# Own rows of the last mixer picked by GpSimd, and own tiles dealt among feature and value tiles

**Profiler page.** The page is one execution under the profiler, slowest core; times in us unless marked ns, Lnnn a source line. Parts: engine busy times, 40 slices in busy tenths (PEclk is TensorE's granted clock), DMA queues, the critical chain, the costliest instruction groups (busy, mean ns, idle before and its releaser), DMA issues.

```text
span 962.3 us, 16055 instructions; the slowest of 8 cores (955.8 to 962.3 us)
## 1 busy us (share of the span) xinstructions
PE 798.1 (83%) x6466; PEld 710.8 (74%) x6466; DVE 697.7 (73%) x1200; ACT 481.3 (50%) x818; POOL 108.3 (11%) x113
## 2 busy tenths in 40 slices
PE   4999999999999998999999999999989978500000
PEld 3877699999999998768899999999987644200000
DVE  3695468887788889955448878888867761487687
ACT  4565457665555767975647655555645250100000
POOL 0000000000000016200000000000000010078770
PEclk9999999999999999998999999999999976855555
DMA  8562255556565564252056556555563396179994
GB/s 268 183 195 89 78 172 169 193 179 196 179 192 180 174 193 137 89 167 74 1 153 214 192 181 192 182 194 179 178 217 111 108 293 222 61 230 332 318 338 183
DMA packets 48313, 172.84 MB, mean 180 GB/s; under 512 B 5520, under 2 KB 6928, under 8 KB 47984
## 3 DMA queue, kind: packets, MB, share of 16 engines
q1 hardware_dynamic: 36672, 129.93, 41.4%
q0 software_dynamic: 10800, 39.33, 12.3%
q10 hardware_dynamic: 768, 2.57, 1.1%
HBM read 170.62 MB, written 0.13 MB: 177 GB/s over the span
## 4 chain that ended last, share of the span: by engine, by line
PE 72%; DVE 11%; POOL 8%; issue 4%; DMA 3%; ACT 2%; POOLq 0%; DVEq 0%; SPq 0%; ACTq 0%
PE ps L568 10%; PE ps L570 10%; PE ps L569 10%; POOL arena L1806 8%; PE ps L598 6%; PE ps L596 6%; PE ps L597 6%; PE ps L615 4%; PE ps L806 2%; DMA arena<-peer_v,ids 2%; DMA ring<-stream 2%; DVE ring_lo L553 1%; PE ps L1054 1%; PE ps L1305 1%; PE ps L954 1%
## 5 line engine op out<-in xcount | busy, mean ns | idle before, releaser
L568 PE MATMUL ps<-ffn_x_hi,ffn_hi 128*128 128x256 f32 x672 | 188.6, 281 | 0.0
L570 PE MATMUL ps<-ffn_x_hi,ring_lo 128*128 128x256 f32 x672 | 188.3, 280 | 0.0
L569 PE MATMUL ps<-ffn_x_lo,ffn_hi 128*128 128x256 f32 x672 | 187.2, 279 | 0.0
L553 DVE TENSOR_TENSOR ring_lo<-ring,ffn_hi 128x1024 fp32r<-128x1024 f32 x132 | 160.2, 1217 | 3.3 <-ACT ffn_hi L546 3.1
L546 ACT ACTIVATE ffn_hi<-ring 128x1024 fp32r<-128x1024 f32 x132 | 138.9, 1055 | 35.9 <-PE ps L598 29.9
L568 PEld LDWEIGHTS ps<-ffn_x_hi,ffn_hi 128*128 128x128 f32 x672 | 126.0, 188 | 0.1
L569 PEld LDWEIGHTS ps<-ffn_x_lo,ffn_hi 128*128 128x128 f32 x672 | 126.0, 187 | 0.0
L570 PEld LDWEIGHTS ps<-ffn_x_hi,ring_lo 128*128 128x128 f32 x672 | 125.8, 187 | 0.0
L1331 PE MATMUL ps<-xT,cst 128*32 128x256 f32 x16 | 1.9, 634 | 120.0 <-DVE xT L2550 120.0
L598 PE MATMUL ps<-hT_hi,ring_lo 128*128 128x256 f32 x352 | 98.9, 281 | 0.0
L597 PE MATMUL ps<-hT_lo,ffn_hi 128*128 128x256 f32 x352 | 98.6, 280 | 0.0
(11 more groups left out here) (568 smaller groups left out, 2010.9 us busy)
## 6 DMA issues: line engine op xcount, KB each, us to landing
ring<-stream SPq DMA_DIRECT2D x241, 512.0 KB, 3.4
arena<-stream POOLq DMA_DIRECT2D x8, 512.0 KB, 10.2
prm<-params SPq DMA_DIRECT2D x1, 1060.0 KB, 14.9
xT<-x_in ACTq DMA_DIRECT2D x2, 512.0 KB, 9.0
arena<-keys ACTq DMA_DIRECT2D x1, 1024.0 KB, 8.9
early<-stream POOLq DMA_DIRECT2D x2, 512.0 KB, 15.4
cst<-consts SPq DMA_DIRECT2D x1, 969.0 KB, 17.9
arena<-arena SPq DMA_DIRECT2D x4, 128.0 KB, 2.4
```

Source lines behind the costliest of these rows:

```text
L553: nc.vector.tensor_tensor(ring_lo[:, n % RING, :], ring[:, n % RING, :], W_HI[name][tile % HI].bitcast(F32), ALU.subtract).then_inc(lo_ok, 1)
L568: nc.tensor.matmul(ps[:, bank, 0:width], w_hi[:, c, :], x_hi[:, c, :], start=(c == 0), stop=False)
L569: nc.tensor.matmul(ps[:, bank, 0:width], w_hi[:, c, :], x_lo[:, c, :], start=False, stop=False)
L570: last = nc.tensor.matmul(ps[:, bank, 0:width], w_lo[:, c, :], x_hi[:, c, :], start=False, stop=(c == KC - 1))
```

**Starting point.**

| what | value |
|---|---|
| median of 3 runs | 967.58 us (964.58 to 970.33) |
| the profiled execution | 964.21 us, span 962.3 us |
| spans of the 8 cores | 955.8 to 962.3 us |
| TensorE busy | 798.1 us (83%) |
| VectorE busy | 697.7 us (73%) |
| ScalarE busy | 481.3 us (50%) |
| GpSimd busy | 108.3 us (11%) |
| DMA | 172.84 MB, mean 180 GB/s |

**Computes.**

```python
h_res = concatenate([meta, x])                 # 16 meta rows + 256 rows
z = _rmsnorm(h_res, norm_mix) @ w_in
mq, mk, mv, mo, mi, mf, fq, fk, fv, ff = split(z)
mq, mk = silu(causal_dwconv(concat(mq, mk)))   # 4 taps
y_m = _mlstm(mq, mk, mv, mo, mi + b_i, mf + b_f, gain)
y_f = _forgetting_attention(fq, fk, fv, ff + b_ff, g_q, g_k)
h_res = h_res + concat(y_m, y_f) @ w_out       # meta rows dropped
h_res = h_res + _peer(_rmsnorm(h_res, g), w_query, sub_keys, u_emb, v_emb)
# _peer: queries, top 16 of product keys, gather rows of u_emb and v_emb
```

**Change tried.** The tiles of the last mixer stand in the stream in the order `MIX_ORDER`: q, fq and og tiles among the feature (`in0` to `in7`) and value (`in8` to `in15`) tiles. GpSimd picks the own rows from the raw residual `xT`, and VectorE multiplies them by the norm factor later. The gates take the raw residual too, with the gain put into their weights. The 16 meta rows of the value product are computed as four column strips side by side. Key norms are summed directly for the score layout, and their factor is applied to the scores. The steps of the own rows run in `between`, behind each half of a value tile. The products with the values go through three row segments in the outer loop and heads in the inner one. Five tiles of the expert queries are loaded early and six when the last value tile is done (before: four early, seven when the output gate's tiles were done). Output tiles come in the order 4 to 7, 0 to 3, expert query chunks in the order 3 to 7, 0 to 2.

```diff
-AHEAD = AHEAD_FREE + AHEAD_SPLIT
+AHEAD_FREE, AHEAD_LATE = 5, 6
+AHEAD = AHEAD_FREE + AHEAD_LATE
+MIX_ORDER = ("in0 in1 in2 in3 in4 q0 q1 in5 q2 q3 in6 fq0 fq1 in7 fq2 fq3 "
+             "in8 og0 in9 og1 in10 og2 in11 og3 in12 in13 in14 in15").split()
+OUT_ORDER = (4, 5, 6, 7, 0, 1, 2, 3)
+PEER_ORDER = (3, 4, 5, 6, 7, 0, 1, 2)
...
     add("nsa_raw", 4), add("nsa_rot_k", 4), add("nsa_q", 8), add("nsa_v", 2), add("cmp", 2), add("nsa_v_late", 2), add("cmp_late", 6)
     add("nsa_o", 8)
     add("ffn1", 3 * FT)
-    add("mix_k", 4), add("mix_fk", 4), add("mix_v", 8), add("mix_q", 4), add("mix_fq", 4), add("mix_og", 4)
-    add("mix_o", 8)
+    add("mix", len(MIX_ORDER)), add("mix_o", 8)
...
+            def own_q(k):
+                w = own_tile(f"q{k}")
+                for c in range(2):
+                    for h in range(2):
+                        last = nc.tensor.matmul(q_half(6, h), xo[:, 2 * k + c, :], w[:, c, quarter(h)],
+                                                start=(k == 0 and c == 0), stop=(k == 3 and c == 1), tile_position=(0, 2 * OWN * h))
+                last.then_inc(tile_done, 1)
+            def own_fq(k):
+                w = own_tile(f"fq{k}")
+                for c in range(2):
+                    for b in range(HPC):
+                        last = nc.tensor.matmul(strip(1, b, P), xo[:, 2 * k + c, CONVP:OWNC], w[:, c, b * P:(b + 1) * P],
+                                                start=(k == 0 and c == 0), stop=(k == 3 and c == 1), tile_position=(0, b * OWN))
+                last.then_inc(tile_done, 1)
+            def own_og(k):
+                w = own_tile(f"og{k}")
+                for c in range(2):
+                    for h in range(MH):
+                        last = nc.tensor.matmul(ps[h * OWN:(h + 1) * OWN, 7, 0:MD], xo[:, 2 * k + c, CONVP:OWNC], w[:, c, h * MD:(h + 1) * MD],
+                                                start=(k == 0 and c == 0), stop=(k == 3 and c == 1), tile_position=(0, h * OWN))
+                last.then_inc(tile_done, 1)
...
+                    own_q(0)
+                    own_q(1)
                 if j == 5:
+                    own_q(2)
+                    own_q(3)
                     pe.wait_ge(r_ok, 8)
                     pe_columns(pe, 7, r_long[:, META:L2])
-            pe.wait_ge(xn_ok, 2 + KC)
-            bank = fm_begin(pe)
-            wg2 = v3(par("w_gates2"), 36)
-            for c in range(KC):
-                last = nc.tensor.matmul(ps[0:36, bank, 0:L2], wg2[:, c, :], xn[:, c, :], start=(c == 0), stop=(c == KC - 1))
-            last.then_inc(small_done, 1)
-            S0 = [(0, META), (META, P), (META + P, P)]
-            VB = [(6, 7), (2, 3), (4, 5)]
-            linv = v3(lin, L2)
-            headsf = v3(con("heads_f"), P)
-            def between(k):
-                if k in (2, 4):
-                    if k == 2:
-                        pe.wait_ge(fm_free, fmc["pe"])
-                        pe.wait_ge(sq_done, 1)
-                    else:
-                        pe.wait_ge(var_done, 2)
-                    for j in range(2):
-                        last = nc.tensor.matmul(ps[:, j, 0:L2], con("ones64"), fsall[:, (k - 2 + j) * L2:(k - 1 + j) * L2], start=True, stop=True)
-                    last.then_inc(fss_done, 1)
-                if k == 5:
-                    pe.wait_ge(row_ok, 1)
-                    pe.wait_ge(var_done, 3)
-                    for r, row in enumerate((4, 5)):
-                        nc.tensor.matmul(ps[:, 0, r * SEQ:(r + 1) * SEQ], con("heads_m")[0:MH, :], linv[0:MH, row, META:L2], start=True, stop=True)
-                    for g in range(2):
-                        last = nc.tensor.matmul(ps[:, 1, g * SEQ:(g + 1) * SEQ], headsf[0:MH + FH, g, :], linv[0:MH + FH, 1, META:L2],
-                                                start=True, stop=True)
-                    last.then_inc(mine_done, 1)
-                if k == KC - 1:
-                    pe.wait_ge(cols_ok, 1)
...
-                          VB, between)
-            pe.wait_ge(own_ok, 1)
-            for k in range(4):
-                n = plan["mix_q"][0] + k
-                w_wait(pe, n)
-                w = v3(ring[:, n % RING, :], 512)
-                for c in range(2):
+                if j == 6:
+                    pe.wait_ge(fm_free, FM2 + 6)
+                    own_fq(0)
+                    own_fq(1)
+                    pe.wait_ge(qrow_ok, 1)
                     for h in range(2):
...
             def turn(dst, src):
                 for s in (1, 2):
                     nc.tensor.transpose(ps[:, dst, s * P:(s + 1) * P], src[:, S0[s][0]:S0[s][0] + P], ident)
                 return nc.tensor.transpose(ps[0:META, dst, 0:P], src[:, 0:META], ident)
...
-                turn(bank, flogv[:, g, :]).then_inc(fpt_done, 1)
+            def own_sums():
+                pe.wait_ge(sq_done, 2)
+                pe.wait_ge(fq_in, 1)
+                nc.tensor.matmul(ps[:, 0, L2:L2 + P], con("ones64"), fsall[:, 4 * L2:FALL], start=True, stop=True).then_inc(fss_done, 1)
+                for g in range(2):
+                    rows = slice(g * FD, (g + 1) * FD)
+                    for b in range(HPC):
+                        last = nc.tensor.matmul(ps[b * OWN:(b + 1) * OWN, g, 0:L2], con("ones")[rows, 0:OWN], fksq[rows, b, :],
+                                                start=True, stop=True, tile_position=(g * FD, b * OWN))
+                last.then_inc(fss_done, 1)
+            def own_rows():
+                pe.wait_ge(row_ok, 1)
+                pe.wait_ge(sd_done, 1)
+                for r, row in enumerate((4, 5)):
+                    nc.tensor.matmul(ps[:, 0, r * SEQ:(r + 1) * SEQ], con("heads_m")[0:MH, :], linv[0:MH, row, META:L2], start=True, stop=True)
+                for g in range(2):
+                    last = nc.tensor.matmul(ps[:, 1, g * SEQ:(g + 1) * SEQ], headsf[0:MH + FH, g, :], linv[0:MH + FH, 1, META:L2],
+                                            start=True, stop=True)
+                last.then_inc(mine_done, 1)
+            def own_scores():
+                pe.wait_ge(cols_ok, 1)
+                nc.tensor.matmul(ps[:, 1, 0:L2], con("heads_m")[0:MH, :], linv[0:MH, 3, :], start=True, stop=True).then_inc(gm_done, 1)
+                pe.wait_ge(msilu_ok, 2)
+                for h in range(MH):
+                    last = nc.tensor.matmul(ps[h * OWN:(h + 1) * OWN, 0, 0:L2], mqv[:, h, :], mkv[:, h, :], start=True, stop=True,
+                                            tile_position=(0, h * OWN))
+                last.then_inc(ms_done, 1)
+            FS_BANK = (1, 7)
+            def forget_bias(g):
+                if g == 0:
+                    pe.wait_ge(mw_ok, 1)
+                else:
+                    pe.wait_ge(og_ok, 1)
+                nc.tensor.matmul(ps[:, FS_BANK[g], 0:L2], headsf[0:MH + FH, g, :], linv[0:MH + FH, 6, :], start=True, stop=True).then_inc(gm_done, 1)
+            def forget_scores(g):
+                pe.wait_ge(fn_ok, 1)
+                pe.wait_ge(mw_ok, 2 + g)
+                for b in range(HPC):
+                    rows = slice(g * FD, (g + 1) * FD)
+                    last = nc.tensor.matmul(ps[b * OWN:(b + 1) * OWN, FS_BANK[g], 0:L2], fall[rows, 4 * L2 + b * OWN:4 * L2 + (b + 1) * OWN],
+                                            fkv[rows, b, :], start=True, stop=True, tile_position=(g * FD, b * OWN))
+                last.then_inc(fs_done, 1)
+            def between(k, t):
+                if t == 1 and k < 4:
+                    own_og(k)
+                if (k, t) == (0, 1):
+                    pe.wait_ge(qrow_ok, 2)
+                    nc.tensor.transpose(ps[:, 0, 0:P], fqrow, ident).then_inc(qt_done, 1)
+                if (k, t) == (1, 1):
+                    own_sums()
+                if (k, t) == (2, 1):
+                    own_rows()
+                if (k, t) == (3, 1):
+                    own_scores()
+                if k == 4:
+                    forget_bias(t)
+                if k == 5:
+                    forget_scores(t)
+                if (k, t) == (5, 1):
+                    pe.wait_ge(sw_ok, 1)
+                    turn(0, sw).then_inc(swt_done, 1)
+                if k == 6:
+                    pe.wait_ge(fexp_ok, t + 1)
+                    turn(FS_BANK[t], flogv[:, t, :]).then_inc(fpt_done, 1)
+            pe.wait_ge(r_ok, 9)
+            pe.wait_ge(fm_free, fmc["pe"])
+            for k in range(KC):
+                n = at("mix_in", KC + k)
+                split_wait(pe, "mix_in", KC + k)
+                w_hi, w_lo = late_w_hi[(KC + k) % HI], ring_lo[:, n % RING, :]
+                terms = ((mix_x_hi, w_hi), (mix_x_hi, w_lo), (mix_x_lo, w_hi))
+                for i, w in enumerate((w_hi, w_lo)):
+                    for s in range(HPC):
+                        last = nc.tensor.matmul(ps[s * OWN:s * OWN + META, 6, 0:QUARTER], xn[:, k, 0:META], w[:, quarter(s)].bitcast(F32),
```

(146 more changed lines are left out.)

**Outcome.** The kernel now needs 0.75% less time.

The changed kernel took 960.45 us (957.67 to 961.12) against 967.58 us, a ratio of 0.9925 with a 95% interval of 0.9908 to 0.9941: about 7 us faster, where 20 were forecast, and outside the range of 940 to 956 us. Measured once more, with the last experiments, it took 959.68 us, ratio 0.9921 (0.9903 to 0.9938).

The account below looks back on a forecast made before the run. The prediction took a serial chain, not a busy TensorE, to bound the stage: expert-query matmuls 18 us earlier, with shorter reciprocal and evener weights 20 us off, giving 947 us, range 940 to 956; weight traffic limits the gain.

Parts of the forecast that it names:

- a serial chain with idle engines: Last mixer stage, from 731.82 us: the kernel is a serial chain there, not a busy TensorE; chance of a faster kernel 0.95.
- the expert-query matmuls start at 804 us: Behind the value tiles: expert-query matmuls start near 804 us instead of 821.8, a gain of 18 us.
- the end of the value tiles: Last value tile: ends at 783 us, or at 786 with some 3 us of new waits.
- the traffic: Behind the last value tile: six tiles ahead requested only then, together with output tiles, limit the gain; no size given.
- output projection and norm: Behind the value products and normalisation: output projection and the next norm take about 12 us.
- 3 to 4 us instead of 14: Attention-times-value matmuls: interleaved over column strips at about the rate of fq, they take 3 to 4 us instead of 14.
- 3 us of new waits ahead of the values: Up to the last value tile's end: some 3 us of new waits; GpSimd's picking must be ready by feature tile 4.
- 2 us more for a shorter reciprocal and evenly spread weights: Whole gain: shortened reciprocal and more evenly spread weights raise it from 18 us to 20 us.
- the 52 us ahead of the expert queries: From 769.74 to 821.78 us: own projections, hand-overs, 6.88 us reciprocal, 14 us of value products, 4.88 us weight wait.
- The moved projections: Between feature and value tiles: about 10.5 us of projections are put there, with some 7 us of row work.
- The slower case in the forecast: GpSimd's picks take over 30 us, VectorE stalls, split tiles starve TensorE, waits eat the 20 us: 972 us; slower chance 0.03.

**Why the forecast was right in direction and wrong in size.**

- **What was right.** The stage of the last mixer was a serial chain with idle engines, and dealing the own tiles and the score work among the feature and value tiles does shorten it: the expert-query matmuls, averaged over the cores, start at 812.2 us instead of 819.6, and the kernel takes 960.45 us instead of 967.58 (ratio 0.9925, 0.9908 to 0.9941).

- **The main cause of the miss: two stretches of waiting took back more than half of what the moved work should have freed.** The forecast had the expert-query matmuls start at 804 us on the slowest core; they start at 813.6. Of these 9.6 us, 5.6 arise ahead of the end of the value tiles (791.6 us against 786) and 4.0 behind it (22.0 us against 18). With the six late weight tiles left out, VectorE's order mended and GpSimd's picks begun later, the kernel took 951.28 us against 959.68 for the changed kernel on the same chip, and the average start came to 801.6 us: that is 18 us ahead of the kernel before, the distance of the forecast. That kernel leaves out six tiles that are needed, so it shows what the waits cost and is no better version.

- **Step that failed: the traffic was named as a limit but not put into the sum.** The forecast said that six expert-query tiles are asked for only when the last value tile is done, beside the output tiles, and then gave output projection and norm 12 us. They took 17.7 us (795.9 to 813.6), as TensorE waited 6.6 us for the last output tile, with DMA 98% busy at about 300 GB/s and no engine computing from 800 to 805 us. Without these six tiles the wait fell from about 6.1 us to 1.5 us on average and the stretch behind the values from about 21.4 to 16.3 us. An estimate from bytes points the same way: six late tiles, the last output tiles and five query tiles of 0.52 MB are some 7 MB, and at the 300 to 340 GB/s of this stretch that is more than 20 us, beside a chain of 16. Not all of it has to be there before the first expert-query matmul: 6.1 MB moved from the values' end to there, in 21.9 us.

- **The products with the values came out shorter than forecast, and much of their gain was lost in the same place.** They were forecast at 3 to 4 us instead of 14 and took 1.6 us. The order of the loops does it: with the products put back head by head, in the otherwise changed kernel, they delayed the output projection by 8 us. Consecutive matmuls then go to the same 32 columns of the array, and also add to the same sums; no run separates the two. But the start of the expert queries moved by only 3.3 us, because the wait for weights shrank from 6 to 0.9 us. The Trainium skill's page "TensorEngine Tiling (Array Packing)", section "Key Properties", says that different tiles of the array can load weights and multiply in parallel; the trace agrees where neighbours in the stream use different strips: 24 matmuls of 128 columns take 1.3 us then, and some 3.2 us, at the same full clock, when they do not.

- **Step that failed: 3 us of new waits ahead of the values.** On the slowest core three waits of TensorE, of 2.6, 4.9 and 1.7 us, stood there, 9.2 us in all. A wait of 2.5 us of the kernel before was gone, so 6.7 us are net, more than twice the 3 us allowed. VectorE runs its stream in order, and the copy of the own query rows, which TensorE wants, stood behind the low part of value tile 8, whose ring tile landed at 738.2 us; moving that one copy only shifted the wait in front of the first value tile (5.0 us). Moving the low parts of tiles 8 and 9 behind the evictions brought the value tiles 3.3 us forward. What was left then were 3.1 us of VectorE's own work on the query rows in front of the first value tile, and 2.9 us at the query transposes, behind a ring tile. The ring of 7 slots seems to have a share in the latter: a tile is asked for only when one seven places ahead of it is used up, and DMA, which moved under 135 GB/s from 716 to 728 us, was 82 to 90% busy in the 12 us behind. How much the ring alone costs was not tried.

- **Step that failed: 2 us more for a shorter reciprocal and evenly spread weights.** The forecast took the kernel before's reciprocal of 6.88 us to lie within the 52 us ahead of the expert queries, and a wait of 4.88 us for a weight tile too. The reciprocal ran from 762.5 to 769.45 us, beside value tiles that kept TensorE busy, and the wait was 1.08 us; 4.88 us is how long the transfer lies on the chain. In the changed kernel the reciprocal over half the elements took 3.54 us, again beside value tiles, and nothing beyond the earlier start was gained: on average the expert queries start 7.4 us earlier, and the time is 7.1 us lower. The moved projections were summed as 10.5 us, though the forecast's own items for them come to 7; they took 9.7 us in the kernel before (3.65, 2.37 and 3.64), so here an item was too small and the sum nearly right.

- **GpSimd did cost something, but not as feared.** The slower case in the forecast had the picks last over 30 us. They took 12 us, and were there long before use. What they cost is the instruction of VectorE that ran beside the first of them: 3.61 us instead of 0.47, with TensorE idle for 2.6 us behind it. Begun behind VectorE's last low part, the picks did the same to an instruction that nobody waits for, and the kernel took 957.58 us against 959.68. The Trainium skill's page "SBUF — State Buffer", section "SBUF: two separate sides", says that VectorE instructions with two SBUF inputs and GpSimd instructions that read SBUF take a shared pair of ports in turn, whole instruction by whole instruction. The trace agrees: GpSimd's pick ran from 699.56 to 703.32 us and VectorE's instruction, begun at 699.99, ended at 703.60.

- **The clock adds a little to each wait.** Behind the wait for the query rows the feature matmuls follow each other at 0.23 us instead of 0.125, at the lower level of 1.2 GHz, for some 3 us, of which a little under half is lost. In return the stretch behind the values, which stood at 0.50 of the full clock before, starts at the full clock.

**What to carry to other kernels.**

When work is moved out of a serial tail, sum up the bytes that the tail still has to bring, by the time they can first be asked for, beside its instructions: the longer of the two sums is the new tail, and here it took back some 5 of 8 us. On an engine that runs in order, put what another engine waits for ahead of everything that itself waits for a transfer, and expect the next such place to show up when the first is mended. An idle GpSimd was free here only where VectorE's instruction beside it was not the one that TensorE waits for.

**What was not expected of the hardware.**

- An instruction of GpSimd over 2048 elements per row delayed a VectorE instruction of 0.47 us by 3.1 us, until it had itself ended, and not by a share; the next ones, of 2.43 us on GpSimd and 3.39 us (instead of 1.22) on VectorE, went the same way.
- Asking for two of six late tiles about 20 us earlier shortened the stretch behind the values by 1.0 to 1.4 us only, where leaving all six out shortened it by 5.
- Loop order alone, with the same matmuls, was worth 8 us over 72 small products, the lower clock that came with it included.
- On one of the chips the granted clock was 0.83 to 0.85 from 100 to 300 us and 0.81 from 600 to 740 us, where it was 1.00 in both other measurements (100 to 300 and 550 to 690 us), and the kernel before took 1029.87 us instead of 967.6.
